# Two small loads moved from SyncE's queue to the head of ScalarE's, in an encoder layer on eight cores

**Trace summary.** One profiled execution on the slowest core, in us unless ns is written; L12 is line 12 of the kernel. 1 busy time (PEld: TensorE's weight loads), 2 busy tenths in 40 slices (PEclk: granted clock), 3 DMA queues, 4 the chain that ended last, 5 costly groups with the idle time before them and its releaser, 6 DMA issues.

```text
span 729.5 us, 5749 instructions; the slowest of 8 cores (724.6 to 729.5 us)
## 1 busy us (share of the span) xinstructions
PE 583.1 (80%) x2561; PEld 228.0 (31%) x2561; DVE 64.6 (9%) x154; ACT 68.1 (9%) x136; POOL 9.4 (1%) x14
## 2 busy tenths in 40 slices
PE   1889989888789877787887778796677768888886
PEld 0434434323233322222222222232122222222555
DVE  1602100000001101100000000000000000000124
ACT  0302300001000001100100001000000000000102
POOL 0100000000000000000000000000000000000001
PEclk9999999979899998799988989887898896777687
DMA  8999999999999999999999999999999999999992
GB/s 271 338 354 340 338 349 343 342 344 344 347 342 336 348 345 341 341 340 353 349 346 340 349 342 344 341 349 347 336 341 344 346 341 341 339 348 346 348 335 107
DMA packets 13417, 245.07 MB, mean 336 GB/s; under 512 B 1648, under 2 KB 2032, under 8 KB 3536
## 3 DMA queue, kind: packets, MB, share of 16 engines
q1 hardware_dynamic: 12848, 243.41, 96.9%
q10 hardware_dynamic: 544, 1.30, 0.7%
HBM read 243.85 MB, written 0.85 MB: 335 GB/s over the span
## 4 chain that ended last, share of the span: by engine, by line
DMA 76%; PE 21%; SPq 1%; DVE 1%; issue 0%; ACT 0%; DVEq 0%
DMA raw<-in_weights 76%; PE acc L422 16%; PE acc L402 2%; PE side L503 1%; SPq L319 1%; PE acc L407 1%; PE side L472 1%; PE acc L423 0%; ACT att L589 0%; PE side L499 0%; DVE att L668 0%; DVE mx L674 0%; DVE sig L775 0%; PE side L414 0%; PE side L453 0%
## 5 line engine op out<-in xcount | busy, mean ns | idle before, releaser
L422 PE MATMUL acc<-raw,hid 128*64 128x512 f32 x256 | 143.0, 718 | 41.5 <-DMA raw<-in_weights 41.5
L422 PE MATMUL acc<-raw,st_a 128*64 128x512 f32 x256 | 138.0, 689 | 39.6 <-DMA raw<-in_weights 39.5
L423 PE MATMUL acc<-raw,hid 128*64 128x512 f32 x256 | 143.0, 718 | 0.0
L423 PE MATMUL acc<-raw,st_a 128*64 128x512 f32 x256 | 138.1, 689 | 0.0
L422 PEld LDWEIGHTS acc<-raw,hid 128*64 128x64 f32 x256 | 39.4, 162 | 140.1 <-issue 80.7
L422 PE MATMUL acc<-raw,x_st 128*64 128x512 f32 x128 | 66.4, 662 | 11.9 <-DMA raw<-in_weights 11.8
L422 PEld LDWEIGHTS acc<-raw,st_a 128*64 128x64 f32 x256 | 37.1, 156 | 123.9 <-issue 83.3
L423 PE MATMUL acc<-raw,x_st 128*64 128x512 f32 x128 | 66.5, 662 | 0.0
L503 PEld LDWEIGHTS side<-pair,z 128*128 128x128 f32 x324 | 44.3, 211 | 35.5 <-issue 35.5
L503 PE MATMUL side<-pair,z 128*128 128x64 f32 x324 | 49.5, 301 | 0.4
L422 PE MATMUL acc<-raw,st_b 128*64 128x512 f32 (+1 forms) x94 | 38.8, 563 | 10.1 <-DMA raw<-in_weights 10.1
(11 more groups left out here) (116 smaller groups left out, 310.6 us busy)
## 6 DMA issues: line engine op xcount, KB each, us to landing
raw<-in_weights SPq DMA_DIRECT2D x55, 3584.0 KB, 34.7
raw<-in_weights SPq DMA_DIRECT2D x9, 2048.0 KB, 33.7
raw<-in_weights SPq DMA_DIRECT2D x10, 1536.0 KB, 32.0
raw<-in_weights SPq DMA_DIRECT2D x3, 1024.0 KB, 39.6
raw<-in_weights SPq DMA_DIRECT2D x4, 512.0 KB, 35.1
xt<-in_x ACTq DMA_DIRECT2D x2, 512.0 KB, 12.0
out_y<-sig SPq DMA_DIRECT2D x2, 256.0 KB, 2.2
con<-in_consts SPq DMA_DIRECT2D x1, 256.0 KB, 8.6
```

Of the source, the lines that this page charges most:

```text
L422: nc.tensor.matmul(acc[n % ACCS][0:T, col:col + cols], stationary(stage, j, k), w, start=first, stop=last)
L423: mm = nc.tensor.matmul(acc[n % ACCS][T:P, col:col + cols], stationary(stage, j, k + 1), w2, start=first, stop=last)
```

**Old kernel.**

- median of 3 runs: 729.94 us (729.76 to 733.68)
- profiled execution, its own time: 731.27 us
- its span, slowest core (3): 729.5 us
- spans of the eight cores: 724.6 to 729.5 us
- TensorE busy in the span: 583.1 us (80%)
- DMA: 245.07 MB, mean 336 GB/s
- queue of the hardware's dynamic DMA, `q1`: 243.41 MB
- queue `q10`: 1.30 MB

**Reference program.**

```python
def trunk_layer(h, p, hist_k, hist_v, hist_u, pos0, lw):
    n1 = rmsnorm(h, lw['g_mix'])
    z = n1 @ lw['w_in']                      # q, k, v, u, g_a, g_b
    ...
    a, new_k, new_v = window_attention(q, k, v, hist_k, hist_v, lw['sinks'])
    a = a @ lw['w_branch_a']
    d = pool_mix(u, hist_u, pos0).reshape(bsz, L, N_POOL_GROUPS, POOL_GROUP_WIDTH)
    d = jnp.einsum('blgc,gce->blge', d, lw['pool_group_w']).reshape(bsz, L, POOL_WIDTH)
    b = (d * lw['pool_scale']) @ lw['w_branch_b']
    m = jax.nn.sigmoid(g_a) * a + jax.nn.sigmoid(g_b) * b
    h = h + m @ lw['w_out']
    hid = rmsnorm(h, lw['g_mlp']) @ lw['w_up']
    h = h + jnp.square(jax.nn.relu(hid)) @ lw['w_down']
    gate = jax.nn.sigmoid(rmsnorm(h, lw['g_ple']) @ lw['w_ple_gate'])
    e = rmsnorm((p @ lw['w_ple_proj']).astype(h.dtype), lw['g_ple_post'])
    h = h + gate * e
    return h, new_k, new_v, new_u
```

**Patch.** The load of the projection's input `p_raw` (64 KB) and that of the constants `con` (256 KB) leave SyncE's queue, which now begins with the weights. ScalarE issues them instead, ahead of `gain`, x, the cache and the history. Buffers, semaphores and all waits stay as they are.

```diff
@@ SyncE
-            nc.sync.dma_start(p_raw[:, :], p_in).then_inc(p_loaded, 16)
-            nc.sync.dma_start(con[:, :], consts).then_inc(con_in, 16)
             for n in range(len(LOADS)):
                 load(n)
@@ ScalarE
+            nc.scalar.dma_start(p_raw[:, :], p_in).then_inc(p_loaded, 16)
+            nc.scalar.dma_start(con[:, :], consts).then_inc(con_in, 16)
             nc.scalar.dma_start(gain[:, :], gains_in).then_inc(gain_in, 16)
             for i in range(2):
                 n = KD * T
```

**After the run.** Run time stayed within half a per cent, up by 0.28%.

| | before | after |
|---|---|---|
| median of 21 runs each, us | 730.29 | 732.25 |
| lowest to highest, us | 729.44 to 733.68 | 731.05 to 739.08 |
| ratio, with its 95% interval | | 1.0028 (1.0015 to 1.0041) |
| profiled execution: its own time, us | 731.27 | 732.87 |
| spans of its eight cores, us | 724.6 to 729.5 | 727.1 to 731.1 |

The time rose by 1.96 us. It was measured again on another chip, with 12 runs: ratio 1.0026 (1.0002 to 1.0051). The forecast was 729.5 us with 731.5 as its upper bound; it started from 729.94 us, the median of 3 of the 21 runs before.

What follows compares the result with a forecast made beforehand. The prediction took the stream of weights to bound the kernel. From 729.94 us, a 0.90 us earlier start gave 729.04 at best; about half was taken and x's delay counted as absorbed: 729.5 us, range 727.3 to 731.5.

Steps and rivals of the forecast that it cites:

- The delay of x: Loads on ScalarE's queue: 320 KB ahead of x delay it by up to 4.3 us, halves to about 14.4 and 21.3.
- The ring absorbs it: Weights' ring: 28 slots of 512 KB, 14.7 MB or 43 us of stream at 341 GB/s, absorb a delay of that size.
- the wait of ScalarE for the second half: Midst of the projection: ScalarE stands still for x's second half, which can put the last panels back a few microseconds.
- The head start: Start of the weights' stream: first load issued 0.90 us earlier, 729.04 us at best; about half taken, for 729.5.
- The stream of weights is what bounds the kernel: Whole kernel: weights are 76% of the chain that ended last; DMA engines always busy from 60 to 100 us, 341 GB/s.
- within 0.5% of before: Whole kernel's time: change within 0.5%, chance 0.90; faster or slower by over 0.5%, 0.05 each.
- The way named as the strongest to slower: TensorE and ring: x's whole 4.3 us delay holds up TensorE, slots come free late, the stream stops: 733.3 us.
- the likeliest case: Whole kernel: 729.5 us, with about half of the 0.90 us earlier start kept and x's delay absorbed in the ring.

**Why the prediction was wrong.**

**Main cause.** The change makes x late. x is multiplied at 30.5 and 36.5 us in place of 10.1 and 17.0. A kernel that keeps every load where it was before, and has only the consumers of x wait (x is multiplied at 33.3 and 38.0 us on its slowest core), loses 0.27% (730.78 us for 728.82), as much as the change itself (0.28%). With x put ahead of the weights again and the two moved loads left in their new place, the ratio is 0.9995 (742.36 us for 742.39).

**A second part.** The two losses are alike only in the time of the slowest core. With x late by a wait alone, the mean span of a core rose by 0.9 us (726.3 for 725.4) and the fastest core of an execution lost nothing (723.7 for 723.7; the difference lies between -0.4 and 0.4). With the change, on another chip, the mean rose by 1.7 us (740.0 for 738.3) and the fastest core by 1.2 us (737.3 for 736.1; between 0.5 and 1.9). So the late start of TensorE alone is only about half of what an average core loses, an estimate from the two means. The rest appears only with the new order of the loads, in which both halves of x stand among rows of weights: in the profiled executions a core's stream ran at 340 GB/s from 40 to 100 us with the change, as the mean of the eight, for 344 before it and 346 with x late by a wait, which is 0.24 MB or 0.7 us less than before. How the order of the loads brings this about isn't shown.

**The delay of x was sized at 4.3 us and is 20.** The forecast took the 6.9 us that lie between the two halves of x before the change as the time of 512 KB, and priced the 320 KB ahead of x by their bytes. But the DMA engines take the two queues in turn. Of each half of x an engine has 8 rows (128 rows over 16 engines), so 6.9 us are 0.86 us a row, and the 16 rows that were moved come to 13.8 us, an estimate from that pair. The rest is that the first half of x had small rows of the other queue for company before the change: while its 128 rows started, 19 rows of weights did; after the change 133 did, and 147 beside the second half. In the kernel after, with 12 to 16 KB rows of weights in between, the halves are 6.0 us apart, 0.75 us for each row; with 16 more rows ahead of x they are 11.6 us apart, 1.45 us for each, as the weights then come in rows of 28 KB. A row of 28 KB is 1.33 us of one engine's sixteenth of 344 GB/s, an estimate from the window's rate. The Trainium skill, page "DMA: Bandwidth & Descriptors", section "Queues, rings and completion order", says that each DMA engine goes round robin between the queues that have work, a packet at a time. The counts of rows agree: about as many rows of weights start as rows of x. That page of the Trainium skill calls packets of 9 to 17 descriptors typical; whether a turn here is one row or several, these counts don't tell. What counts for a small load is therefore how many rows are ahead of it and how large the rows of the other queue are, and not its bytes.

**"The ring absorbs it" was wrong.** The ring does hold 43 us of stream, and in the profiled execution of the kernel after the stream isn't seen to stop. But TensorE begins the queries 16 us late (39.70 us for 23.68), and must then work without idle time: 49.95 of the 50 us from 100 to 150, for 44.42 before. (With 16 more small rows for each DMA engine ahead of x, it came at 44.2 and 55.8 us, the stream did stop for 10 us, and the kernel took 746.60 us for 728.82.) The forecast named the wait of ScalarE for the second half and gave it a few microseconds; ScalarE stood for 23.0 us, and TensorE behind it for 17.0. Where the clock is full from 100 to 150 us, TensorE catches up and the stream keeps its rate. Where the clock is lower there, the stream slows with it: on a core with a clock of 0.81 the weights came at 244 to 283 GB/s from 100 to 130 us, and on one with 0.90 and x late by a wait at 323 for 344. Before the change a clock of 0.93 in this stretch, and of 0.84 in the next 50 us, left the stream at 344 GB/s. A smaller ring alone, 21 slots for 28, with x early, cost nothing (ratio 0.9997), so a thin reserve doesn't cost by itself; the low clock cost where TensorE had no spare time.

**The head start was there and was lost.** The weights were issued 0.89 us sooner, as said, and after 10 us the slowest core of the profiled execution had 0.72 MB more than that of before (251 GB/s for 179). From 10 to 40 us the same 0.72 MB came less (328 GB/s for 352), the stretch in which the small rows that used to go first took their turns. This term was forecast at half of 0.90 us, and nothing of it was left at 40 us. In the variant with x ahead of the weights they are issued at 1.65 us again, so no run shows a head start with x early.

**What held.** The stream of weights is what bounds the kernel, and the change stays within 0.5% of before. The way named as the strongest to slower was late x, late TensorE, late slots, and then a stop of the stream; all but the stop occurred. That 732.25 us is near the 733.3 that it was priced at is luck: the price was a delay of 4.3 us passed on in full, and what happened is a delay of 20 us of which some 2 us came through. This way was left out of the likeliest case because of the steps above, and the range ended 0.75 us too low. Some 0.35 us of that is the starting point, 729.94 us from 3 runs where 21 give 730.29; the measured rise of 1.96 us is still over the 1.56 that the range allowed for.

**What stays open.** How much of the median's 2 us comes by way of lower clocks isn't settled: in the profiled execution of the kernel after, the stretch from 100 to 150 us ran at full clock and at 344 GB/s, and yet the mean of its eight spans was 729.5 us for 727.7. The second part is told from zero by the fastest cores over 12 runs, but the rates from 40 to 100 us come from one profiled execution of each kernel, so where it arises is not certain. The kernel with x ahead of the weights makes x early and takes it out of the turns at once, so no run has an early x with both halves among rows of weights. The ratios of the slowest core's time (1.0007 to 1.0046 for the late x alone, 1.0015 to 1.0041 for the change) are too wide to part the two.

**What to carry to other kernels.**

Before a stream of large rows is put at the head of one queue, while another queue still has small loads that the compute engines need, count the small rows that the other queue must still deliver, and price each at one row of the stream as well as its own bytes (0.75 us beside rows of 12 to 16 KB here); inputs that start the compute engines belong ahead of the stream or beside other small rows. When a delay is to be absorbed by a buffer, look not only at whether the buffer is deep enough but at how much idle time the engine behind it has in the stretch where it catches up, at the lowest clock that the records show.

**What the runs showed of the hardware that was not expected.**

- A 4 KB row of x cost 0.75 us of its queue's time beside rows of 12 to 16 KB and 1.45 us beside rows of 28 KB.
- The Trainium skill, page "Trainium Kernel Development and Optimization", section "Key Constraints", says that issuing from several engines saves only the issue time of the sequencer. This case agrees in what was saved, 0.89 us of issue time; beside that x came 20 us later.
- TensorE's lower clock reached the DMA stream where TensorE had no idle time: a granted clock of 0.81 of the full 2.4 GHz and a DMA share of 0.73 from 110 to 120 us, beside a core of the same execution with 1.00 and 341 GB/s. Of the 7.0 us of stream that this core lost from 100 to 150 us, it made up about half later, and ended 3.6 us behind.
- Two chips differed by 1.9% in the same kernel before (728.82 and 742.39 us), seven times the effect; only ratios to runs on the same chip could show it.
